# One fp32 transformer stack: index weights folded into the keys' output, the recurrence's first four outputs with K outside, fewer squares added on GpSimd at the second mixer, the last norm factor by token

### What does this kernel compute?

```python
def rms_norm(x, g):
    return x * lax.rsqrt(jnp.mean(x * x, axis=-1, keepdims=True) + 1e-6) * g

# layer 0: z = h @ w_in, split into q, k, v (1024 each), qi (16 heads x 64), ki (64), wi (16), u (1024)
logits = jnp.einsum('bqhd,bsd->bqhs', q_idx, k_idx)          # index scores, 16 heads, one key of 64
score = jnp.einsum('bqhs,bqh->bqs', relu(logits), w_idx) * (64 ** -0.5) * (16 ** -0.5)
_, sel = lax.top_k(where(admissible, score, -inf), 64)       # then attention over the selected keys

# layer 1 (the second mixer): attention in c_out, a gated recurrence in d_out
_, h = lax.associative_scan(combine, (a, bterm), axis=1)
d_out = h * gelu(y_in, approximate=True)                     # width 1024
m = jnp.concatenate([c_out, d_out], -1) @ w_out
x = x + rms_norm(m, post_g)                                  # then FFN; two hybrid layers follow

return rms_norm_2(x, final_norm_g)                           # the very last norm
```

### Which lines change?

Four parts. (1) The index keys (64 rows) and the index weights (16 rows) come from one output of the index run; the separate run for the weights (two outputs, four units) is gone. A DMA copies the keys to the upper 64 partitions, and two small matmuls against the identity turn the weights to tokens on partitions. (2) The first four outputs of RUN_LRU are computed together, block by block over K, in four banks (`lead_lru`), without the dummy matmuls; VectorE forms the low half of the first piece directly behind its gate. (3) At the second mixer GpSimd adds 13 squares instead of 15, and TensorE takes the last three tiles itself; two weight splits of VectorE that come at the end of that stage are put into the next one. (4) The factor of the very last norm is formed for 2 columns (one per token half) and spread by a matmul with a diagonal, as the other norms do it, instead of for 128x256 elements.

```diff
@@ -142,7 +142,7 @@
                 self.tail = last or kind == "m"
 
         FFN = {l: [Run(64, KT, "f", "H", "ffn", l, wide=True), Run(16, FF_T, "f", "HID", "m", wide=True)] for l in (0, 1)}
-        RUNS_INDEX = [Run(9, KT, "f", "H", "f", AB_QI), Run(2, KT, "v", "H", "v", AB_WI)]
+        RUN_INDEX = Run(9, KT, "f", "H", "f", AB_QI)
         RUN_U, RUN_Q, RUN_K = (Run(8, KT, "f", "H", "f", at) for at in (AB_U, AB_Q, AB_K))
         RUN_V = Run(8, KT, "q", "H", "q", AB_V)
         RUN_POOLED, RUN_HEADS = Run(16, UB, "f", "POOLED", "part"), Run(16, UB, "f", "HEADS", "m")
...
@@ -156,8 +156,7 @@
         def schedule(e):
 
             e.first_norm()
-            for r in RUNS_INDEX:
-                e.run(r)
+            e.run(RUN_INDEX)
             e.index()
             e.run(RUN_U)
             e.windows()
...
@@ -402,16 +401,24 @@
             for m in range(full * BANKS, r.n):
                 step(m // BANKS, m % BANKS)
 
-        first = sum(r.n for r in (*RUNS_INDEX, RUN_U, RUN_Q, POOL_RUN, RUN_K, RUN_V, RUN_POOLED, RUN_HEADS))
+        first = sum(r.n for r in (RUN_INDEX, RUN_U, RUN_Q, POOL_RUN, RUN_K, RUN_V, RUN_POOLED, RUN_HEADS))
         second = sum(r.n for r in (*FFN[0], RUN_C, RUN_X, Q_RUN, KN_RUN, KV_RUN, LRU_RUN, RUN_Y, RUN_LRU, FIRST_HEADS, LAST_HEADS))
         UP_OUTPUTS = first, first + second
         SUMMED_ADDED = (0, 1, 3, 5, 7, 9, 10)
+        ADDED = (15, 15, 15, 13, 15, 15, 15)
+
+        def added_until(n):
+            return sum(ADDED[:n])
         FIRST_UNITS = ((0,), (1, 2), (3,)) + ((),) * 5
         FINAL = ((0, 4), (4, 4), (8, 4), (12, 2), (14, 2))
 
         def lead_banks(o0):
 
             return [BANK[4], BANK[5], BANK[6], BANK[(o0 + 3) % BANKS]]
+
+        def lru_banks(o0):
+
+            return [BANK[(o0 + o) % BANKS] for o in range(BANKS)]
 
         def quad_banks(o0, quad):
 
...
@@ -538,6 +545,23 @@
                 step_no(c, "rs_done")
                 c["normed"] = None
 
+            def lead_lru(u0, o0):
+                banks = lru_banks(o0)
+                pe.wait_ge(sem("bank_free"), o0)
+                for h in range(4):
+                    pe.wait_ge(sem("lo_done"), u0 + h + 1)
+                    order = [(kk, o) for kk in (0, 1) for o in range(BANKS)] if h < 3 else \
+                            [(kk, o) for o in range(BANKS) for kk in (0, 1)]
+                    for kk, o in order:
+                        k = 2 * h + kk
+                        if o == 0:
+                            pe.wait_ge(sem("lru_lo"), k + 1)
+                        last = product(banks[o], (u0 + h) % SPLIT, 4 * kk + o, *lru_halves(k), k == 0, k == UB - 1)
+                        if k == UB - 1 and o < BANKS - 1:
+                            last.then_inc(sem("lru_lead_out"), 1)
+                    last.then_inc(sem("unit_used"), 1)
+                    tick(c)
+
             def square_sums(tiles):
 
                 if tiles[0] == 0:
...
@@ -558,12 +582,16 @@
 
                 at = lambda t: BANK[7][:, T + t:T + t + 1]
                 tokens_of = lambda tile, t: TM[:, tile, t * P:(t + 1) * P]
-                pe.wait_ge(sem("sq_added"), 15 * step_no(c, "added"))
-                mm(at(0), tokens_of(4, 0), ones[:, 0:1], start=True, stop=False)
-                pe.wait_ge(sem("sq_done"), 16 * step_no(c, "event"))
-                mm(at(0), tokens_of(3, 0), ones[:, 0:1], start=False, stop=True)
-                mm(at(1), tokens_of(4, 1), ones[:, 0:1], start=True, stop=False)
-                mm(at(1), tokens_of(3, 1), ones[:, 0:1], start=False, stop=True).then_inc(sem("summed"), 1)
+                n = step_no(c, "added")
+                pe.wait_ge(sem("sq_added"), added_until(n))
+                done = 16 * step_no(c, "event")
+                for t in (0, 1):
+                    mm(at(t), tokens_of(4, t), ones[:, 0:1], start=t == 0, stop=False)
+                for k in range(ADDED[n - 1], 16):
+                    pe.wait_ge(sem("sq_done"), done - 15 + k)
+                    for t in (0, 1):
+                        last = mm(at(t), tokens_of(k % 4, t), ones[:, 0:1], start=False, stop=k == 15 and t == 1)
+                last.then_inc(sem("summed"), 1)
 
             def spread(bank):
 
...
@@ -594,6 +622,9 @@
                 if led:
                     c["lead"] = False
                     lead(r, u0, o0)
+                if r is RUN_LRU:
+                    lead_lru(u0, o0)
+                    led = BANKS
 
                 def step(i, j):
                     if r.form == "v":
...
@@ -618,10 +649,6 @@
                                 pe.wait_ge(sem("mixed_lo"), step_no(c, "mixed"))
                             if r.src == "POOLED" and isinstance(i, int) and i == 0 and j == 0:
                                 pe.wait_ge(sem("pool_lo"), k + 1)
-                            if r.src == "LRU" and isinstance(i, int) and i == 0 and j == 0:
-                                if k == 0:
-                                    occupy(BANK[o0 % BANKS], 7)
-                                pe.wait_ge(sem("lru_lo"), k + 1)
                             if r.src == "HEADS" and isinstance(i, int) and i == 0 and j == 0:
                                 pe.wait_ge(sem("p_head_lo"), k + 1)
                             ends = k == 0, k == r.blocks - 1
...
@@ -702,10 +729,17 @@
 
             def scores(o0):
                 pe.wait_ge(sem("bank_free"), o0)
+                for t in (0, 1):
+                    last = mm(BANK[4][:, 16 * t:16 * t + 16], BIG[64:80, AB_MISC, t * P:(t + 1) * P], ident[64:80, 64:80],
+                              start=True, stop=True)
+                last.then_inc(sem("index_weights"), 1)
+                yield
+                yield
                 for n in range(32):
                     t, h = divmod(n, 16)
                     if n == 0:
                         pe.wait_ge(sem("keys_padded"), 1)
+                        pe.wait_ge(sem("keys_moved"), 16)
                     if n >= 4:
                         pe.wait_ge(sem("rectified"), n - 3)
                     mm(BANK[4 + n % 4][:, 0:P * (t + 1)], big(AB_QI + h // 2, t * P, (t + 1) * P),
...
@@ -902,6 +936,10 @@
                     later(80, heads("diff", l, o0 + 21, o0 + 41)), later(104, heads("moba", l, o0 + 29, o0 + 45)),
                     later(105, head_norm(M[:, 4:8, :], (BANK[5], BANK[5]))))
 
+            def finish():
+                sums_by_token()
+                spread(BANK[c["output"] % BANKS])
+
             nothing = lambda *a, **k: None
             head_ready = lambda at: lambda k: pe.wait_ge(sem("p_head_lo"), HEADS_AB + at + k + 1)
             schedule(Engine(
...
@@ -995,12 +1033,25 @@
                 high(u0 + SPLIT + 7, 0, 0)
                 tick(c)
 
+            def lead_lru(u0, o0):
+                for h in range(3):
+                    high(u0 + SPLIT + h, 0, 0)
+                    tick(c)
+                for o, bank in enumerate(lru_banks(o0)):
+                    if o < BANKS - 1:
+                        act.wait_ge(sem("lru_lead_out"), o + 1)
+                    else:
+                        act.wait_ge(sem("unit_used"), u0 + 4)
+                    A(M[:, o, :], bank[:, 0:T], ACT.Copy).then_inc(sem("bank_free"), 1)
+                high(u0 + SPLIT + 3, 0, 0)
+                tick(c)
+
             def run(r, beside=None, l=0):
                 u0, o0 = begin(c, r.units, r.n)
                 upo = r.blocks // UB
                 per = BANKS * upo
                 if r.kind in ("m", "add"):
-                    e = step_no(c, "added") - 1
+                    e = added_until(step_no(c, "added") - 1)
                     if r.kind == "m" or r.last:
                         table_of_roots()
                 if r.kind == "ffn":
...
@@ -1103,15 +1157,22 @@
                     if early and m < r.n - 1:
                         leave(m, BANK[(o0 + m) % BANKS])
 
-            def post_norm(name, l, pre, pl):
+            def root_by_token():
+
                 act.wait_ge(sem("mean_sq"), step_no(c, "rstd"))
                 A(small(ROOT_COL, 2), small(MEAN_COL, 2), ACT.Sqrt).then_inc(sem("root"), 1)
+
+            def post_norm(name, l, pre, pl):
+                root_by_token()
                 c["lead"], c["scale"] = (pre, pl), True
 
             def index():
-                c["side"] = later(2, scores())
-
-            def scores():
+                c["side"] = later(1, scores(c["output"]))
+
+            def scores(o0):
+                act.wait_ge(sem("bank_free"), o0)
+                act.dma_start(BIG[64:128, AB_KI + 1, :], BIG[0:64, AB_MISC, :]).then_inc(sem("keys_moved"), 16)
+                yield from rest(3)
                 for n in range(32):
                     t = n // 16
                     act.wait_ge(sem("logit"), n + 1)
...
@@ -1422,9 +1483,8 @@
                             TT(X[:, k, :], X[:, k, :], TM[:, 8 + k % 2, :], ALU.add).then_inc(sem("x_new"), 1)
                         else:
                             halve(k, pre, pl)
```

(61 more changed lines are left out.)

### What did one profiled run look like?

One profiled execution on the slowest core, in us unless ns is written; L12 is line 12 of the kernel. 1 busy time (PEld: TensorE's weight loads), 2 busy tenths in 40 slices (PEclk: granted clock), 3 DMA queues, 4 the chain that ended last, 5 costly groups with the idle time before them and its releaser, 6 DMA issues.

```text
span 2806.9 us, 51383 instructions
## 1 busy us (share of the span) xinstructions
PE 2761.5 (98%) x18932; PEld 2519.8 (90%) x18932; DVE 1917.4 (68%) x2733; ACT 1373.1 (49%) x1931; POOL 518.6 (18%) x487
## 2 busy tenths in 40 slices
PE   8999999999999999999999999999999999999998
PEld 8998998888888899998888888899989989998987
DVE  6685578777744687668777754587676766667675
ACT  5434555445544457545454543453445554344553
POOL 1150025444411000022444421100000020000001
PEclk9999999999999999999999999999999999999999
DMA  7455445555555454444655555545545555554454
GB/s 251 162 168 185 150 145 186 186 185 187 177 194 185 152 173 159 141 145 154 190 183 186 184 188 187 165 159 165 179 152 166 165 187 166 166 178 155 162 167 141
DMA packets 132573, 482.69 MB, mean 172 GB/s; under 512 B 15040, under 2 KB 15296, under 8 KB 132288
## 3 DMA queue, kind: packets, MB, share of 16 engines
q1 hardware_dynamic: 130608, 475.06, 52.0%
q10 hardware_dynamic: 1808, 5.39, 0.6%
HBM read 477.25 MB, written 2.10 MB: 171 GB/s over the span
## 4 chain that ended last, share of the span: by engine, by line
PE 90%; DVE 5%; ACT 2%; POOL 2%; issue 1%; DMA 0%; DVEq 0%; ACTq 0%; POOLq 0%
PE BANK L462 32%; PE BANK L467 29%; PE BANK L468 15%; PE BANK L483 8%; DVE WLO L1363 2%; PE BANK L875 1%; ACT WHI L928 1%; PE BANK L547 1%; PE BANK L865 1%; PE BANK L474 1%; PE BANK L492 0%; PE BANK L887 0%; POOL M L2106 0%; DVE M L1850 0%; PE BANK L711 0%
## 5 line engine op out<-in xcount | busy, mean ns | idle before, releaser
L1363 DVE TENSOR_TENSOR WLO<-RING,WHI 128x1024 fp32r<-128x1024 f32 x902 | 1113.1, 1236 | 664.0 <-ACT WHI L928 657.4
L928 ACT ACTIVATE WHI<-RING 128x1024 fp32r<-128x1024 f32 x902 | 953.8, 1059 | 1102.5 <-PE BANK L468 533.7
L462 PE MATMUL BANK<-H,WHI 128*128 128x256 f32 x5184 | 953.8, 286 | 12.6 <-DVE H L1373 9.3
L462 PEld LDWEIGHTS BANK<-H,WHI 128*128 128x128 f32 x5184 | 812.2, 192 | 21.9 <-issue 15.5
L462 PE MATMUL BANK<-H,WLO 128*128 128x256 f32 x2592 | 734.4, 283 | 0.0
L467 PE MATMUL BANK<-H,WHI 128*128 128x512 f32 x2048 | 727.2, 400 | 3.0 <-DVE WLO L1363 3.0
L468 PE MATMUL BANK<-H,WLO 128*128 128x256 f32 x2048 | 574.9, 281 | 0.0
L467 PE MATMUL BANK<-BIGR,WHI 128*128 128x512 f32 x1536 | 541.9, 398 | 2.6 <-DVE BIGR L2005 2.6
L462 PEld LDWEIGHTS BANK<-H,WLO 128*128 128x128 f32 x2592 | 498.1, 192 | 0.0
L467 PEld LDWEIGHTS BANK<-H,WHI 128*128 128x128 f32 x2048 | 384.8, 188 | 99.5 <-issue 3.9
L468 PE MATMUL BANK<-BIGR,WLO 128*128 128x256 f32 x1536 | 430.5, 280 | 0.0
(11 more groups left out here) (295 smaller groups left out, 2345.7 us busy)
## 6 DMA issues: line engine op xcount, KB each, us to landing
RING<-w SPq DMA_DIRECT2D x902, 512.0 KB, 3.4
X<-xT ACTq DMA_DIRECT2D x4, 512.0 KB, 9.8
outT<-M SPq DMA_DIRECT2D x3, 512.0 KB, 3.0
TB<-tab ACTq DMA_DIRECT2D x1, 1216.5 KB, 5.5
V<-vec ACTq DMA_DIRECT2D x1, 644.0 KB, 8.3
TM<-BIG ACTq DMA_DIRECT2D x16, 32.0 KB
TM<-BIG ACTq DMA_DIRECT2D x8, 64.0 KB
outT<-M SPq DMA_DIRECT2D x2, 256.0 KB, 3.2
```

The lines of the kernel that those rows point to most:

```text
L462: last = mm(bank[:, 0:T], wt[s][:, kk, :], x, start=start and n == 0, stop=stop and n == 2)
L928: A(WHI[at % SPLIT][:, :, :], RING[at % RAW][:, :].rearrange("p (k n) -> p k n", k=UB), ACT.Copy)\
L1363: TT(WLO[at % SPLIT][:, :, :], RING[at % RAW][:, :].rearrange("p (k n) -> p k n", k=UB), WHI[at % SPLIT][:, :, :].bitcast(f32), ALU.subtra ...
```

### What were the times without the change?

| what | value |
|---|---|
| median of 3 runs | 2807.81 us (2806.49 to 2809.21) |
| profiled execution, its span | 2808.7 us, 2806.9 us |
| TensorE busy, share of the span | 2761.5 us, 98% |
| VectorE, ScalarE, GpSimd busy | 68%, 49%, 18% |
| chain that ended last: TensorE's share | 90% |
| DMA: weight queue's share of 16 engines | 52.0% |
| TensorE's wait for GpSimd's sums at the second mixer (about 1254 us) | 2.0 us |
| last norm: from VectorE's mean to its first scaled output | 2795.90 to 2798.59 us |
| last norm: the reciprocal of 128x256 | 1.75 us |

### Did it help?

Change in run time: -0.49%.

The changed kernel took 2789.68 us (median of 14 runs, 2778.76 to 2797.45) against 2803.49 us for the kernel before (14 runs, 2796.59 to 2809.87): a ratio of 0.9951, 95% interval 0.9938 to 0.9964. The forecast was 2792.6 from 2807.8 us, a ratio of 0.9946. The total came out; several of its terms did not.

The account below looks back on a forecast made before the run. The prediction took TensorE, busy 98% of the span and carrying 90% of the chain of waits, to bound the kernel: 2807.8 - 11.5 + 2.6 - 5.0 - 0.9 - 0.4 = 2792.6 us, range 2788.5 to 2798.

Parts of the forecast that it names:

- work taken out of TensorE: Index stage: dropping the index weights' separate run removes four weight units and 96 matmuls, worth 11.5 us.
- The stall that was charged: First index score: TensorE waits for VectorE's copy of the transposed weights, which costs 2.6 us.
- The recurrence: Start of RUN_LRU: about 5.5 us were lost before; four outputs together, with the low half earlier, save 5.0 us.
- Fewer squares on GpSimd: Second mixer: TensorE's 2.0 us wait on GpSimd shrinks by about 0.9 us.
- The last factor by token: Very last norm: forming the final factor, 2795.90 to 2798.59 before, gets 0.4 us shorter.

### Why the total was right and half of its terms were not

**The main cause: work taken out of TensorE.** The forecast said that the separate run for the index weights, four weight units and 96 matmuls, is worth 11.5 us. In the two traces the index stage itself (from VectorE's split of the first unit to that of the first unit of u) shrank from 62.61 to 50.93 us, 11.7 us; in all six profiles without that run it took 50.1 to 51.1 us, in the two with it 61.6 and 62.6 us. With that run alone put back, the rest of the change kept, the kernel took 0.9995 (0.9980 to 1.0009) of the time before, against 0.9951 (0.9938 to 0.9964) for the whole change. So this part makes most of the measured gain; what the other three parts of the change add, some 0.2% at most, the times do not tell from nothing.

**The stall that was charged was not there.** The forecast charged 2.6 us because TensorE's first index score would come before VectorE's copy of the weights. It read the order wrongly. TensorE's side stream rests for two weight units, turns the weights with two small matmuls, rests again and scores behind the fifth unit, not behind the fourth. The first score stands at 80.33 us, 0.2 us behind the end of the copy, and TensorE does not wait. With TensorE's scores moved one unit earlier, the wait was 2.57 us: its length was right and its place wrong. The time from the first unit to the end of k then grew by 5.9 us, with the clock down to 0.54 behind the wait, so such a stall would have cost more than was charged for it.

**The same later start costs elsewhere.** The forecast left out what follows the scores. VectorE's top-k rounds come later too, and one of them, 1.4 us, fell between two evictions of the short pool stage. TensorE then waited 3.63 us for a bank, where it had waited twice for 1.4 us before, and ran on at a granted clock of 0.50. From the index stage to the end of k 11.7 - 8.2 = 3.5 us of the gain were given back. With VectorE's top-k rounds put one unit later the wait was 2.2 us, the clock stayed at 1.00, and 2.8 of the 3.5 us came back; the other 0.7 us were not traced.

**The recurrence gave at most 0.9 us in place of 5.0.** The forecast was that the first four outputs, taken block by block, start as soon as four blocks are ready. Its 5.0 us were large by its own rows: from the dummies' start to the last block, 1142.80 - 1135.77 = 7.0 us pass, and 2.8 us of products leave some 4.2 us to be had, not 5.5. The blocks were ready in time. But the new order opens four banks at once, and the fourth still held the last output of the run before; its eviction stands in VectorE's order behind the second gated product, so TensorE stood still for 3.09 us. The old order needed one bank. And without the dummy matmuls that idle time sent the clock to half: with the dummies put back into the wait, the run before it (y) and the recurrence's own run together took 112.53 us, at full clock, 1.5 us less than after. Without them the new order took 114.0 to 115.1 us in five profiles, and the old order 114.6 and 114.9 us in two. So no gain of the new order without dummies is shown.

**Fewer squares on GpSimd** were to give 0.9 us. At equal clock they gave 1.3 us from last to first product (7.32 to 5.99 us), of which 0.6 us is left sixteen weight units into the FFN. The pair of profiles shows 3.9 us, but 2.5 of them belong to a clock fall in the profile before, which did not return when the 2.0 us wait was put back.

**The last factor by token** was to give 0.4 us; mean to first scaled output went from 2.69 to 2.43 us, 0.3 us in one pair of profiles.

By the two traces the parts add up to -11.7 + 3.5 - 0.9 - 1.3 - 0.3 = -10.7 us, at the lower end of what was measured (0.0036 to 0.0062 of 2803.5 us: 10.1 to 17.4 us). The forecast of -15.2 us lies in that interval as well, and that its total came so near is partly luck. The stall that did not come stands against the 3.5 us given back elsewhere, and the recurrence's 4.1 us of excess against some 3 us by which the medians (13.8 us apart) exceed the traces' sum and for which no stretch of the change accounts.

TensorE's clock read 1.00 (2.4 GHz) ahead of the waits of 3.63 and 3.09 us and 0.50 (1.2 GHz) in the products behind them. Behind the 2.0 us wait of the second mixer it read 0.57 over eight microseconds in the profile before, and 1.00 in the run that put this wait back. The Trainium skill, TensorE: Matmul & The Clock Gate, section "What's actually happening", says that the array's clock is at half unless recent activity has released it. The traces agree for the two longer waits; behind the 2.0 us wait the clock went either way.

### What carries over to other kernels?

When a side stream is moved by a unit, follow every later piece of it on every engine: what it collides with may lie a hundred microseconds on. An order that opens several banks at once needs all of their evictions, so look where the last one stands in the evicting engine's program. And dummy matmuls in a wait are not waste if the clock falls without them: here 3.2 us of them in a 3.1 us wait saved 1.5 us. Take the wait out first, then the dummies.

### What was not expected of the hardware?

The wide products of an FFN ran at two speeds at the same granted clock. Groups of TensorE by shape, 500 to 900 us, before and then after:

```profile
L467 PE MATMUL BANK<-H,WHI 128*128 128x512 f32 x741 | 261.9, 399 | 0.0
```

```profile
L474 PE MATMUL BANK<-H,WHI 128*128 128x512 f32 x717 | 248.6, 391 | 0.0
```

From 440 to 900 us, TensorE busy throughout at a clock of 1.00, the trace before has 2605 matmuls and the trace after 2655. The first FFN took 557.2 to 557.4 us in four of the eight profiles (before, the index weights' run put back, the recurrence's old order put back, 15 squares put back) and 548.0 to 549.5 us in the other four (after, later top-k rounds, dummies put back, earlier scores); the second FFN took 548.3 us in the profile with the index weights' run put back and 557.5 to 560.8 us in the rest. No experiment changed the FFNs, so the 7.9 us between the two traces there are not put down to the change. What sets the speed stays open. The runs of the kernel before spread in the same measure: seven of 14 lie at 2796.6 to 2800.5 us and seven at 2806.5 to 2809.9 us. In the 19 runs beside the experiments six lie in the lower group and thirteen in the upper, which is why its median moved from 2803.49 to 2807.52 us. That the FFNs' speed makes these groups was not shown.
